# S5 output matrices placed on their block diagonal by 32 small loads instead of two loads and a masked copy

### What is the reference?

```python
def s5_mixer(u, a_re, a_im, log_dt, b_re, b_im, c_re, c_im, d_skip, w_glu):
    ...
    _, _, x_re, x_im = lax.associative_scan(combine, (a_re_t, a_im_t, bu_re, bu_im), axis=0)
    y = (jnp.einsum('sbgp,gcp->bsgc', x_re, c_re.astype(f32))
         - jnp.einsum('sbgp,gcp->bsgc', x_im, c_im.astype(f32))).reshape(B, S, S5_WIDTH)
    y = y + d_skip.astype(f32) * ug.reshape(B, S, S5_WIDTH)
    ...

for l in range(DEPTH):
    h = rmsnorm(x, norm_mix[l])
    z = h @ w_in[l]
    ...                                   # attention, s5_mixer(u, ...), gated merge
    x = x + merged @ w_out[l]
    x = x + hier_moe(rmsnorm(x, norm_ffn[l]), ...)
```

### Which lines change?

The C matrices are loaded straight into their places in `scm`, each group of 16 channels by a transfer of its own: 2 (real, imaginary) x 2 x 4 x 2 = 32 transfers a layer instead of 2. The rest of `scm` is cleared once, by VectorE, at the start of the program. The mask, its three operations on VectorE at the start, the iota under it and the two masked copies per layer go. TensorE's transposes wait for `s5_in` itself.

```diff
-        c_rows = view(108, 2, 2, DH)
...
-        N_POOL = 22
+        N_POOL = 21
...
-        N_DVE_CONST = 5
+        N_DVE_CONST = 6
...
-            step(pool.iota(half_i, [[SCH, 2]], base=0, channel_multiplier=1))
...
                 for i, name in enumerate(("s5_c_re", "s5_c_im")):
-                    small(s5_in, c_rows[:, i, :, :], lay(name, l).rearrange("(k g) c n -> k (g c) n", k=2).rearrange("k p n -> p k n"))
+                    cv = lay(name, l).rearrange("(k j g) c n -> k j g c n", k=2, g=2)
+                    for k in range(2):
+                        for j in range(4):
+                            for g in range(2):
+                                r = 32 * j + SCH * g
+                                small(s5_in, scm[r:r + SCH, i, k, DH * g:DH * g + DH], cv[k, j, g])
                 small(s5_in, sd[0:CH, :], lay("s5_d", l).rearrange("(t c) -> c t", c=CH))
                 weights(1)
                 weights(2)
...
-        N_S5_IN = 16 * (2 + 2 + 2 + 2 + 1)
+        N_S5_IN = 16 * (2 + 2 + 2 + 32 // 2 * 2 + 1)
...
-                    pe.wait_ge(c_placed, 2)
+                    pe.wait_ge(s5_in, N_S5_IN)
...
-            dve.memset(bbw[:, :, :, :], 0.0).then_inc(dve_const, 1)
+            for tile in (scm[:, :, :, :], bbw[:, :, :, :]):
+                dve.memset(tile, 0.0).then_inc(dve_const, 1)
...
-            link0.do(TS(half_i, half_i, SCH, SCH, ALU.bitwise_and, ALU.bitwise_xor))
-            link0.do(dve.tensor_copy(of_half[:, :], half_i))
-            link0.do(TS(of_half[:, :], of_half[:, :], 1.0 / SCH, None, ALU.mult))
...
                 dve.wait_ge(s5_in, N_S5_IN)
-                for g in range(2):
-                    TS(scm[:, :, :, DH * g:DH * g + DH], c_rows, of_half[:, g:g + 1], None, ALU.mult).then_inc(c_placed, 1)
```

More of the change, by code:

```diff
@@ L232, in trunk @@
         causal_h = sb("causal_h", [P, P], BF16)
-        half_i = view(125, 2).bitcast(I32)
         cmpmask_h = sb("cmpmask_h", [P, NT, NCMP + 1], BF16)
@@ L255, in trunk @@
         scm = sb("scm", [P, 2, 2, P])
-        of_half = sb("of_half", [P, 2])
         sd = sb("sd", [P, NST])
@@ L308, in trunk @@
         s5_dt = sem("s5_dt")
-        c_placed = sem("c_placed")
         s5_ang = sem("s5_ang")
```

### Where does the old version spend its time?

One profiled execution on the slowest core, in us unless ns is written; L12 is line 12 of the kernel. 1 busy time (PEld: TensorE's weight loads), 2 busy tenths in 40 slices (PEclk: granted clock), 3 DMA queues, 4 the chain that ended last, 5 costly groups with the idle time before them and its releaser, 6 DMA issues.

```text
span 2092.0 us, 21154 instructions
## 1 busy us (share of the span) xinstructions
PE 1711.7 (82%) x7510; PEld 805.7 (39%) x7510; DVE 550.3 (26%) x1712; ACT 399.5 (19%) x953; POOL 64.1 (3%) x116
## 2 busy tenths in 40 slices
PE   5999899996977877887379989999969787877872
PEld 3863344443332332323148634444433232323320
DVE  6661245425000000000257502454340000000002
ACT  4111444112111111111041123341221111011010
POOL 0000000000000000000100000000000000000001
PEclk9999999998998999989689999999979999989896
DMA  7221010443899999999461211004439999999993
GB/s 190 56 81 41 23 39 21 161 171 121 344 429 427 428 429 428 427 428 429 162 171 44 72 41 41 21 21 161 181 121 399 428 429 429 427 429 428 428 427 137
DMA packets 118206, 505.73 MB, mean 242 GB/s; under 512 B 36976, under 2 KB 73840, under 8 KB 93552
## 3 DMA queue, kind: packets, MB, share of 16 engines
q1 hardware_dynamic: 106320, 461.75, 54.9%
q0 software_dynamic: 7200, 26.22, 3.3%
q10 hardware_dynamic: 4608, 16.78, 2.0%
HBM read 481.65 MB, written 23.07 MB: 241 GB/s over the span
## 4 chain that ended last, share of the span: by engine, by line
PE 54%; DMA 33%; DVE 4%; ACT 4%; issue 2%; POOL 1%; SPq 1%; POOLq 0%; DVEq 0%; ACTq 0%
DMA arena<-in_expert_up 14%; PE bank L956 13%; DMA arena<-in_expert_gate 12%; PE bank L654 12%; PE bank L675 12%; PE bank L869 5%; DMA arena<-in_expert_down 5%; PE bank L804 2%; PE bank L826 2%; PE bank L836 2%; PE bank L707 1%; PE bank L789 1%; DMA arena<-h_rows,table 1%; ACT arena L1132 1%; POOL arena L504 1%
## 5 line engine op out<-in xcount | busy, mean ns | idle before, releaser
L956 PE MATMUL bank<-arena 128*64 128x512 f32 x2688 | 739.6, 636 | 143.8 <-DMA arena<-in_expert_up 79.4
L956 PEld LDWEIGHTS bank<-arena 128*64 128x64 f32 x2688 | 253.8, 146 | 478.3 <-issue 478.3
L675 PE MATMUL bank<-hT,arena 128*128 128x512 f32 x512 | 267.6, 620 | 14.5 <-ACT arena L1112 13.1
L1728 DVE TENSOR_TENSOR arena<-arena,bank 128x512 f32<-128x512 f32 x32 | 22.0, 687 | 910.1 <-PE bank L956 910.1
L956 PE MATMUL bank<-spare_slot,arena 128*64 128x512 f32 x384 | 190.2, 653 | 49.7 <-DMA arena<-in_expert_up 22.6
L956 PEld LDWEIGHTS bank<-spare_slot,arena 128*64 128x64 f32 x384 | 55.7, 150 | 166.5 <-issue 166.5
L869 PE MATMUL bank<-arena,hT 128*128 128x512 f32 x256 | 115.1, 604 | 4.2 <-DVE hT L1603 4.2
L654 PE MATMUL bank<-arena,hT 128*128 128x256 f32 (+1 forms) x512 | 117.4, 392 | 0.0
L675 PEld LDWEIGHTS bank<-hT,arena 128*128 128x128 f32 x512 | 83.6, 193 | 74.9 <-issue 48.4
L1561 DVE TENSOR_REDUCE nbias<-bank 128x1 f32<-128x31 f32 (+4 forms) x192 | 63.3, 383 | 176.0 <-PE bank L807 97.8
L654 PEld LDWEIGHTS bank<-arena,hT 128*128 128x128 f32 x512 | 99.3, 195 | 17.1 <-issue 1.0
(11 more groups left out here) (331 smaller groups left out, 1428.8 us busy)
## 6 DMA issues: line engine op xcount, KB each, us to landing
arena<-in_expert_gate SPq DMA_DIRECT2D x56, 2048.0 KB, 29.0
arena<-in_expert_up SPq DMA_DIRECT2D x56, 2048.0 KB, 30.5
arena<-in_expert_down SPq DMA_DIRECT2D x56, 2048.0 KB, 30.4
arena<-in_w_in SPq DMA_DIRECT2D x26, 1024.0 KB, 5.6
spare_slot<-in_expert_gate SPq DMA_DIRECT2D x8, 2048.0 KB, 26.7
spare_slot<-in_expert_up SPq DMA_DIRECT2D x8, 2048.0 KB, 28.7
y_rows<-arena ACTq DMA_DIRECT2D x32, 512.0 KB, 10.1
spare_slot<-in_expert_down SPq DMA_DIRECT2D x8, 2048.0 KB, 26.8
```

Of the source, the lines that this page charges most:

```text
L675: r = pe.matmul(bank[:, FB, :], lhs, rhs, start=(k == 0), stop=last)
L956: r = pe.matmul(dst[CAP * e:CAP * e + CAP, :], moving[:, k, CAP * e:CAP * e + CAP], slot_of(first + e)[:, k, cols], start=(k == 0), stop=( ...
L1728: TT(hid, silu, bank[:, 3, :], ALU.mult).then_inc(act_ready, 1)
```

### What were the times without the change?

| | |
|---|---|
| median of 3 runs | 2089.12 us (2088.63 to 2093.83) |
| profiled execution's own time | 2093.83 us |
| its span | 2092.0 us |
| mean granted TensorE clock | 0.929 of full speed |
| PE busy | 1711.7 us (82%) |
| DVE busy | 550.3 us (26%) |
| ACT busy | 399.5 us (19%) |
| DMA moved | 505.73 MB in 118206 packets |

### Faster or slower?

Slower: a run takes 0.75% more time than it did.

The changed kernel took 2105.88 us (median of 6, 2103.45 to 2108.39) beside 2089.98 us for the kernel before (median of 6, 2086.88 to 2093.83): a ratio of 1.0075, 95% interval 1.0061 to 1.0089, slower by about 16 us. The profiled execution has a span of 2110.2 us, against 2092.0 before.

What follows compares the result with a forecast made beforehand. The prediction took TensorE, which hardly waits, as the bound, stalled by late weights at each layer's head. Layer 1's nothing or 4.8 us and layer 2's 4.7 or 11.4 made +4.7 or +16; leaning longer, it said 2101 us, between 2092 and 2111.

Steps and rivals of the forecast that it cites:

- Price of one issue: On SyncE's queue at the head of each layer, each small C issue takes 0.5 us, 16 us for 32.
- The hold of the queue: SyncE's first C issue lasted 7.09 us because the queue was full; small issues either slip in meanwhile or wait too.
- The long case: Small issues wait out the hold too: TensorE stands still 4.8 us in layer 1 and 11.4 in layer 2, together +16 us.
- Landing of the weights: At each layer's head, projection weights land about 6 us after their issue; in layer 2 at 1085.6 or 1092.3, against 1081.
- The sum: TensorE's waits at the heads of layers 1 and 2 together add +4.7 or +16 us, leaning to the longer.
- The late S5 parameters: Late S5 parameters hold back VectorE's S5 chain, but its later slack takes that; no loss added.
- Nothing gives it back: Behind the layer heads, later loads wait for computed results, so nothing gives the loss back.
- The start: At the program's start, removing three tiny operations about pays for the added memset.

### Why was the prediction right in direction, and which terms were off?

The prediction was 2101 us, between 2092 and 2111; measured were 2105.88 us, slower by 16 us (ratio 1.0075, 1.0061 to 1.0089).

**The main cause.** The change puts 30 more issues per layer on SyncE's queue, ahead of the projection weights and of the semaphore that the S5 parameters share. The time from the first C issue to the first weight issue grew from 8.3 to 24.4 us in layer 2, and from 8.3 to 23.2 us in layer 1, with the DMA engines 7% busy during the 15 us of small issues. TensorE came to the C transposes and the next projection before their inputs. Adding 30 such issues to the kernel before, and nothing else, made it slower by 12.0 us, 0.48% (0.31 to 0.66), with waits of about 3.0 and 9.7 us against the change's 3.6 and 9.6; of what is missing to the change's 15.9 us most is the slower clock behind the waits, which cost 3.5 us there and 6.1 in the changed kernel. Moving the change's 32 transfers to ScalarE's queue brought it back to 0.09% above the kernel before (-0.01 to 0.20).

**Price of one issue: right.** The prediction took 0.5 us for each small issue, from neighbouring rows at 0.52 to 0.60. Measured were 0.50 us for the first 16 and 0.46 for the rest.

**The hold of the queue: half wrong.** The prediction took the 7.09 us of the first C issue for a full queue, set two cases beside each other, +4.7 us (the small transfers slip in meanwhile) and +16 us (they wait), and leaned to the longer with some slipping in early. None did: the first 4 KB transfer was held 7.09 us in layer 1, exactly what the one of 64 KB had been, and 8.39 us in layer 2. The long case was the true one, and the 2101 us was too low by the part that hedged. That the queue was full is not shown: for 5 of the 7.09 us the DMA engines were 5% busy and moved next to nothing. Whatever stood at that place was held alike, 7.07 us for a load of 1 KB when the C loads had left the queue and 7.01 us for a weight load of 1 MB when the weights were put ahead, and each time the hold ended about as the two loads of B ahead of it landed. So it comes from what stands ahead of the issue that is held, and not from that issue's own size; the B loads themselves were not varied, and what makes the hold stays open.

**Landing of the weights: right.** Predicted were about 6 us behind their issue; TensorE went on with them after 46.30 - 40.63 = 5.7 and 1097.30 - 1091.89 = 5.4 us.

**A term that was missing: the clock.** The prediction counted waits only. By the time the next projection started, the waits had added 4.0 and 10.4 us. After each of them the granted clock was 0.50, that is 1.2 of 2.4 GHz, so that the 32 matmuls of that projection took 16.9 and 17.0 us and not 13.9: 3.0 and 3.1 us more. With matmuls put into the wait of layer 1 the clock there stayed at 1.00 and the same 32 took 13.90 us. The Trainium skill, in "TensorE: Matmul & The Clock Gate", section "Part 1: The HAM clock gate", says that the throttled clock is the default and that activity releases it. The trace agrees: 0.50 after a wait of 3.6 us, and 1.00 where matmuls filled it.

**The sum: close in part by luck.** The waits of the long case were sized fairly (16.2 us summed, 14.4 measured), and the clock's 6.1 us came on top. In the two profiled executions the sum is 14.4 + 6.1, less 0.6 at the start and 1.8 given back, or 18.1 us, against 18.2 between their spans; the medians lie 15.9 us apart. So the long case came within 1 us of the measured median because a missing term and several smaller ones of the other sign, with 2.3 us between that pair and the medians, nearly cancel.

**The late S5 parameters: wrong, though it cost the sum nothing.** The prediction said that slack behind VectorE's S5 chain would take their delay. For VectorE that fits, as the lag grew no more after the third projection had started. But the C transposes stand between two projections on TensorE and need them directly: in layer 2 TensorE first stood 6.72 us for the parameters and only then 2.83 us for the weights. Both stood behind the same issues. With the weights issued first, TensorE waited 8.0 and 15.0 us for the parameters alone, and the kernel was 1.22% slower than the kernel before.

**Nothing gives it back: nearly right.** The lag was 6.4 us after the head of layer 1, 6.1 at the start of layer 2, 19.7 after its head and 18.2 at the end, so 1.8 of some 20 us came back. That is less than single executions of one kernel differ (2103.45 to 2108.39 us).

**The start: a small miss.** The three removed operations were to pay for the added memset; the first projection started 0.59 us earlier. The memset delayed the issue of the positions by 0.42 us, but VectorE went on with them at 9.43 us as before (9.42), now without the three operations (0.61 us).

The Trainium skill, in "DMA: Bandwidth & Descriptors", section "Issuing engines are not separate DMA queues", says that transfers begun by different engines share the same 16 DMA engines, and that spreading them saves only the time of initiating them, usually small beside the transfer. The trace agrees with the sharing: on ScalarE's queue the last C transfer took 4.6 us to land among the weights, against 1.5 with the DMA engines 7% busy. For 4 KB transfers in a row the measurement decides against "small": 32 issues at 0.46 to 0.50 us are 15 us ahead of the weights, while each transfer landed in 1.6, and moving just these issues to another engine's queue took nearly all of the loss away.

### What carries over to other kernels?

Price a transfer by its place in the issuing queue as well as by its bytes: here a 4 KB transfer delayed everything issued behind it by 0.5 us, and 30 more of them by 15 us, while the masked copies that they replaced took 0.6 us a layer on an engine that was not the limit. Before splitting a load, find the first thing behind it in its queue that TensorE waits for, and compare the added issue time with the slack of that; then add what a lower clock costs after the wait (here 1.7 to 3.1 us for each). If small loads must be, the queue of an engine that is idle then can take them: here that left 0.09% of loss, where the change as made cost 0.75%.

### What was not expected of the hardware?

- The issue behind the two loads of B was held 7.0 to 7.1 us in layer 1, whether it was for 1 KB, 4 KB, 64 KB or 1 MB, with the DMA engines 5% busy for most of that time.
- The hold is not SyncE's alone: ScalarE's queue, with only a few 4 KB transfers of its own under way, was held for 2.09 and 4.10 us among its first issues, while SyncE's queue was held as well. What the two share was not tried.
- With the four large weight issues moved ahead of the small ones, they took 12.1 us of the queue in layer 1, and the small ones still began with a hold, of 2.9 us.
- The cost of the clock behind the wait varied between runs with much the same wait: in layer 2 the 32 matmuls took 3.1 us longer than at full clock in the changed kernel (waits of 6.72 and 2.83 us) and 1.7 us longer in the kernel before with 30 loads added (7.34 and 2.31 us).
